# Loading every expert unit of the known blocks as two 2 MB transfers, with a semaphore for each half

## What was changed

The pairs, so far used for units 5 to 16, are used for every unit from 5 on, in the loop and behind it as well. The first half of a unit reports to a new semaphore, `half_in`, and the second to `e_in`. TensorE waits for `half_in` before parts 0 and 1 and for `e_in` before parts 2 and 3; SyncE issues each half when the matching half of the unit before it in the same place has been used.

```diff
-PAIRED = 17
+        half_in = [sem(f"half_in{s}") for s in range(PLACES // 4)]
 def dmas_of(i):
-            return 4 if i in (2, 3, 4) else 0 if i == KEPT else 2 if 5 <= i < PAIRED else 1
+            return 4 if i in (2, 3, 4) else 0 if i == KEPT else 1
 def pair_of_four(i, e, half):
                 sp.dma_start(place_at(4 * (i % 4) + 2 * half, 2),
-                             expert_src(x, of, q)[:, half * 4 * D:(half + 1) * 4 * D]).then_inc(e_in[i % 4], 16)
+                             expert_src(x, of, q)[:, half * 4 * D:(half + 1) * 4 * D]).then_inc((half_in, e_in)[half][i % 4], 16)
             for i in range(5, unrolled):
                 held = i - 8 if i - 4 == KEPT else i - 4
-                if i < PAIRED and i != KEPT:
+                if i != KEPT:
                     for half in range(2):
                         sp.wait_ge(w_used, used(held) - 2 + 2 * half)
                         pair_of_four(i, 0, half)
-                elif i != KEPT:
-                    sp.wait_ge(w_used, used(held))
-                    four(i, 0)
             with sp.Fori(0, trips) as g:
                 for i in range(unrolled, unrolled + 12):
-                    sp.wait_ge(w_used, 4 * LOADS * g + used(i - 4))
-                    four(i, 4 * g)
+                    for half in range(2):
+                        sp.wait_ge(w_used, 4 * LOADS * g + used(i - 4) - 2 + 2 * half)
+                        pair_of_four(i, 4 * g, half)
             for i in range(unrolled + 12 * trips, fours):
-                sp.wait_ge(w_used, used(i - 4))
-                four(i, 0)
+                for half in range(2):
+                    sp.wait_ge(w_used, used(i - 4) - 2 + 2 * half)
+                    pair_of_four(i, 0, half)
 def at(n):          # in fixed_unit(g, j), TensorE
-                    count = sum(dmas_of(j) for j in range(i % 4, i + 1, 4))
-                    pe.wait_ge(e_in[i % 4], 48 * g + 16 * count)
+                    units = range(i % 4, i + 1, 4)
+                    if i < 5:
+                        pe.wait_ge(e_in[i % 4], 16 * sum(dmas_of(j) for j in units))
+                    elif part < 2:
+                        pe.wait_ge(half_in[i % 4], 48 * g + 16 * sum(1 for j in units if j >= 5 and j != KEPT))
+                    else:
+                        pe.wait_ge(e_in[i % 4], 48 * g + 16 * sum(dmas_of(j) for j in units))
```

## What the kernel has to compute

```python
def expert_block(args):
    xb, e = args
    hgu = xb @ w_gate_up[e] + b_gate_up[e]          # w_gate_up[e]: 1024 x 2048, 8 MB
    h_gate, h_up = jnp.split(hgu, 2, axis=-1)
    h_gate = jnp.minimum(h_gate, SWIGLU_LIMIT)
    h_up = jnp.clip(h_up, -SWIGLU_LIMIT, SWIGLU_LIMIT)
    act = h_gate * jax.nn.sigmoid(SWIGLU_ALPHA * h_gate) * (h_up + 1.0)
    return act @ w_down[e] + b_down[e]              # w_down[e]: 1024 x 1024, 4 MB

ys = lax.map(expert_block, (xs, block_e)).reshape(P, D)
out = jax.ops.segment_sum(ys * row_w[:, None], row_tok, num_segments=T + 1)[:T]
```

## Where the time went without the edit

| what | before |
|---|---|
| time, median of three (lowest, highest) | 1296.94 us (1296.41, 1299.07) |
| profiled execution: its own time, its span | 1297.86 us, 1296.1 us |
| TensorE matmul busy | 1247.1 us (96%) |
| VectorE busy | 579.3 us (45%) |
| ScalarE busy | 292.8 us (23%) |
| DMA, whole span | 467.37 MB, mean 361 GB/s |
| granted TensorE clock, mean | 0.996 |
| chain that ended last | PE 67%, DMA 30%, DVE 2%, issue 1% |

### Profiler output for the unedited kernel

How to read it: one execution, slowest core, us unless ns; L and a number is a source line. 1 busy time by engine, 2 the same in 40 slices (tenths; PEclk the granted TensorE clock), 3 DMA queues, 4 the chain that set the end, 5 groups by cost and what they waited for, 6 DMA issues and landing times.

```text
span 1296.1 us, 21325 instructions
## 1 busy us (share of the span) xinstructions
PE 1247.1 (96%) x8627; PEld 703.9 (54%) x8627; DVE 579.3 (45%) x1120; ACT 292.8 (23%) x524; POOL 14.2 (1%) x38
## 2 busy tenths in 40 slices
PE   8999999999999999999999899999999999999996
PEld 8999999999983443334333333333333333333332
DVE  6898999986954232223222222222222222222231
ACT  5453444545641110111101100110011010110011
POOL 1000000000000000000000000000000000000000
PEclk9999999999999999999999999999999999999999
DMA  9554443445899999999999999999999999999995
GB/s 352 201 195 138 178 170 130 161 165 208 309 399 418 426 412 431 422 429 430 434 432 430 434 433 428 434 433 428 436 432 428 435 433 432 430 433 423 429 428 227
DMA packets 30674, 467.37 MB, mean 361 GB/s; under 512 B 4617, under 2 KB 5561, under 8 KB 6827
## 3 DMA queue, kind: packets, MB, share of 16 engines
q1 hardware_dynamic: 30635, 466.82, 86.4%
HBM read 465.17 MB, written 1.64 MB: 360 GB/s over the span
## 4 chain that ended last, share of the span: by engine, by line
PE 67%; DMA 30%; DVE 2%; issue 1%; ACT 0%; DVEq 0%; SPq 0%; POOL 0%; ACTq 0%
PE pb L919 20%; PE pb L650 18%; DMA work<-in_w_gate_up 11%; PE pb L946 10%; DMA work<-in_w_down 7%; DMA split_w<-in_w_gate_up 5%; DMA split_w<-in_w_down 4%; PE pb L976 3%; DMA late_w<-in_w_down 2%; PE pb L869 2%; PE pb L811 2%; PE pb L737 1%; PE pb L739 1%; PE pb L738 1%; PE pb L938 1%; PE pb L591 1%
## 5 line engine op out<-in xcount | busy, mean ns | idle before, releaser
L1818 DVE TENSOR_SCALAR work<-pb 64x512 f32<-64x512 f32 x64 | 43.7, 683 | 521.1 <-PE pb L926 519.9
L919 PE MATMUL pb<-work,ubuf 128*64 128x512 f32 x1024 | 229.3, 600 | 17.3 <-DMA work<-in_w_gate_up 17.3
L650 PE MATMUL pb<-parts,whi 128*128 128x272 f32 (+1 forms) x1248 | 204.1, 285 | 0.0
L650 PEld LDWEIGHTS pb<-parts,whi 128*128 128x128 f32 x1248 | 172.4, 188 | 2.8 <-issue 2.8
L919 PEld LDWEIGHTS pb<-work,ubuf 128*64 128x64 f32 x1024 | 74.6, 138 | 160.0 <-issue 146.1
L1338 DVE TENSOR_TENSOR wlo<-work,whi 128x1024 fp32r<-128x1024 f32 x104 | 126.4, 1222 | 28.4 <-ACT whi L1079 27.5
L1079 ACT ACTIVATE whi<-work 128x1024 fp32r<-128x1024 f32 x104 | 109.9, 1060 | 106.3 <-PE pb L650 84.5
L650 PE MATMUL pb<-parts,wlo 128*128 128x272 f32 (+1 forms) x624 | 126.1, 283 | 0.0
L919 PE MATMUL pb<-split_w,ubuf 128*64 128x512 f32 x544 | 119.8, 593 | 6.5 <-DMA split_w<-in_w_gate_up 6.5
L946 PE MATMUL pb<-work,ubuf 128*64 128x512 f32 x544 | 123.7, 596 | 1.4 <-DMA work<-in_w_down 0.9
L919 PE MATMUL pb<-late_w,ubuf 128*64 128x512 f32 x480 | 105.8, 593 | 7.3 <-DMA late_w<-in_w_gate_up 7.3
(11 more groups left out here) (272 smaller groups left out, 1226.8 us busy)
## 6 DMA issues: line engine op xcount, KB each, us to landing
work<-in_w_gate_up SPq DMA_DIRECT2D x24, 4096.0 KB, 30.7
late_w<-in_w_gate_up SPq DMA_DIRECT2D x12, 4096.0 KB, 30.8
work<-in_w_down SPq DMA_DIRECT2D x11, 4096.0 KB, 29.1
split_w<-in_w_gate_up SPq DMA_DIRECT2D x11, 4096.0 KB, 30.8
work<-in_w_in SPq DMA_DIRECT2D x39, 1024.0 KB, 4.8
work<-in_w_gate_up SPq DMA_DIRECT2D x16, 2048.0 KB, 19.1
split_w<-in_w_down SPq DMA_DIRECT2D x6, 4096.0 KB, 29.1
late_w<-in_w_down SPq DMA_DIRECT2D x6, 4096.0 KB, 28.1
```

Source lines behind the costliest of these rows:

```text
L650: ins = pe.matmul(pb[:, bank + j, 0:TALL - t0], w[:, x, k * UNIT + j * P:k * UNIT + (j + 1) * P], of, start=first and w is whi and of is x ...
L919: ins = pe.matmul(pb[u * SLOTS:(u + 1) * SLOTS, bank, :], xT[:, 2 * i + k, :], w[:, k, u * HID:(u + 1) * HID], start=(i == 0 and k == 0), ...
L1818: dve.tensor_scalar(hg, pb[0:SLOTS, 4 + s, :], LIMIT, None, ALU.min).then_inc(min_rdy, 1)
```

## Timing with the edit

The edit hardly moved the run time (+0.35%).

| | before | after |
|---|---|---|
| median of seven runs each, taken together | 1298.08 us | 1302.44 us |
| lowest, highest | 1296.16, 1299.07 us | 1301.12, 1303.43 us |
| span of the profiled execution | 1296.1 us | 1300.0 us |

The ratio of after to before is 1.0035, with a 95% interval of 1.0025 to 1.0045. At 1298.08 us that is 4.5 us more, between 3.2 and 5.8 us. It is slower by more than the 0.2% that the prediction set as its bound.

The account below looks back on a forecast made before the run. The prediction took the weight stream through full DMA engines as the bound: 285.2 MB at 427 GB/s instead of 431 adds 6.2 us to 1296.9 us, giving 1303.1 us. It predicted 1303 us, range 1297.5 to 1309 us.

Parts of the forecast that it names:

- the 0.2% that the prediction set as its bound: Whole kernel: slower by over 0.2% had 75%, within 0.2% had 17%, faster by over 0.2% had 8%.
- its sum: Units 17 to 84: 285.2 MB take 667.9 us, not 661.7 us; +6.2 us on 1296.9 us gives 1303.1 us.
- What bounds the kernel: From about 430 us on: the weight stream through 16 full DMA engines sets the end, not TensorE.
- an earlier start on a unit: TensorE begins a unit at 2 MB; claimed off the path, since later weights land no sooner.
- an earlier refill: Queue refills a half two steps earlier; claimed off the path, since it already holds about three transfers.
- The direction and the reason: Units 17 to 84: slower, as twice the half-size packets and twice the completion packets are on the path; 75% for over 0.2%.
- the step that failed: Units 17 to 84: twice as many small completion packets are on the path; no separate size given.
- The term that was mis-sized: Full engines move 431 GB/s with 4 MB transfers, 427 GB/s with 2 MB ones; +6.2 us over units 17 to 84.
- The way to the other side: Lower rate belongs to the 1190 us stretch: 431 GB/s stays, TensorE gains 4.9 us once, about 1292 us; over 0.2% faster: 8%.

## Afterwards

### Why the prediction was right, and where its sum was off

**The main cause.** The change cuts each row of a 4 MB unit of weights into two DMA packets of 16 KB in place of one of 32 KB, and the DMA engines, which have no free time in this stretch, spend a fixed time on each packet. This cost 0.23 us in every block of weights (29.37 us and not 29.14) and made the kernel 4.5 us slower. The six forms that were run show it (a completion is the small packet by which an engine reports that its part of a transfer is done):

| units 17 to 84 | large packets in 540 us | completions | us a block | time against before |
|---|---|---|---|---|
| one transfer, 32 KB a row (before) | 7,234 | 900 | 29.14 | 1 |
| two transfers by alternate rows, 32 KB | 7,207 | 1,777 | 29.15 | 0.9997 |
| one transfer, 2 x 16 KB a row | 14,127 | 887 | 29.37 | 1.0033 |
| two transfers by columns, 16 KB, old waits | 14,118 | 1,767 | 29.36 | 1.0042 |
| the change (16 KB, half waits) | 14,123 | 1,768 | 29.37 | 1.0035 |
| four transfers by columns, 8 KB | 27,816 | 3,478 | 29.83 | 1.0119 |

The time follows the second column and not the third. A block has three units of 128 rows, or 24 rows for each of 16 engines. The change adds 24 packets for an engine, and 0.23 us / 24 is 9.6 ns each; four transfers add 72, and 0.69 us / 72 is 9.6 ns each. It is the same for 16 KB and for 8 KB packets, so it is a cost of each packet and not of its bytes. What an engine does in this time stays open: each further packet is also a further jump to another address, and no run separates the two.

**What bounds the kernel: right.** The prediction said that the stream of weights sets the end and that neither an earlier start on a unit nor an earlier refill is on the path. The profile after has the DMA share at 1.00 to 1.01 in every window from 470 to 1275 us, and taking both out again, with the pairs kept, left the time of a block at 29.36 us against 29.37. The time from issue to landing rose from 30.8 to 35.1 us although a transfer was halved. Transfers were issued into a queue that was nearly always full anyway. The one exception is small and was not foreseen: from 515 to 520 us, where the first of the units that the change cuts are queued, the DMA share was 0.92 before and 1.01 after. Compared with the run that had the pairs but neither the earlier start nor the earlier refill, the change moved 0.17 MB more from 505 to 530 us, 0.4 us of the stream, and in the times of the kernels this does not show (ratios to before 1.0035 and 1.0042, with intervals that overlap). TensorE has slack: before the change one group of its gate_up matmuls took 8.79 us and not 7.09 (at 891 us): after a wait of 2.0 us it ran in part at 1.2 GHz and not at 2.4 (granted clock 0.64 from 891.6 to 895.0 us). The landings of weights kept their pace all the same. (The prediction put its idle time at 5 to 7 us in 90; the windows from 650 to 1190 us have 4.4 to 6.8.)

**The direction and the reason: half of the reason was right.** The prediction laid the cost on twice as many packets of half the size, together with twice as many completions. The packets are the cost. That the completions are on the path as well was the step that failed: they have no cost that shows. Doubled alone, by loading alternate rows, they left the kernel at 1297.10 us against 1297.32 us and a block at 29.15 us against 29.14, so the three further completions of an engine in a block cost some 0.01 us together, where the 24 data packets cost 0.23. The Trainium skill's page DMA: Bandwidth & Descriptors, section Anatomy of one DMA — SWDGE (gpsimd) path, says of the write that ends a transfer: "The trn2 sem-write bubble is tiny (~1 cycle)". The section describes transfers issued from GpSimd, and here SyncE issues them; the run agrees, with 29.15 us a block against 29.14.

**The term that was mis-sized.** The sum took 431 GB/s for 4 MB and 427 GB/s for 2 MB transfers, the second from 80 us at the end of the trace, and got 6.2 us. The time from block to block gives the rates more sharply: 12.583 MB in 29.14 us are 431.8 GB/s, and in 29.37 us they are 428.4 GB/s. For 285.2 MB that is 660.5 and 665.7 us, 5.2 us. The measured 4.5 us (3.2 to 5.8) holds it; the traced spans differ by 3.9 us. The 0.4 us of the earlier refill may be part of the rest, which was not settled. That the sum came so near was partly luck. A rate from a short window counts some packets in and some out at its edges: one packet of 16 KB on each of 16 engines is 0.26 MB, which is 3 GB/s in 80 us, and 1 GB/s is worth 1.5 us of the time. The two stretches from which 427 was read, at 470 and at 1190 us, gave 426 and 428 in the profile after.

**The way to the other side: did not come.** The prediction gave 1292 us if the lower rate belonged to its stretch of the trace and not to the size of transfers. The rate fell in the middle of the trace as soon as rows were cut there (from 431 to 429 GB/s at 740 to 830 us), and the half unit of earlier TensorE work left no gain behind the last wait: from its end to the end of the kernel it was 53.6 us before and after.

### What to carry to other kernels

Before a transfer is cut, see in the windows whether the DMA engines have free time; if their share is 1.00, look at the bytes of one packet, that is of one unbroken run in a row, and not at the bytes of the transfer. A cut that leaves the rows whole and still spans all partitions costs no DMA time (1297.10 us against 1297.32 us here), while a cut of the columns costs about 9.6 ns of an engine for each further packet. But the first kind lets only a consumer begin earlier that can use every second partition: the matmuls here read all 128, so for them the cut must go by columns, and its price must be set against what the earlier start is worth. Here that was nothing. A semaphore for each half shortens the longest wait (2.0 to 1.5 us here) and gains nothing where the rate at which the weights arrive sets the end.

### What the runs showed of the hardware that was not expected

Two transfers of 64 neighbouring partitions each ran at 210 GB/s, against 432 GB/s for two transfers of every second partition, with the same 32 KB rows and the same number of transfers; the kernel took 1995.02 us (1925.48 us in its fastest run) and 1297.10 us. The engines showed as busy in both, so a full share doesn't say that the engines work at their best rate. The Trainium skill's page SBUF — State Buffer, section Door 1: The DMA port swizzle, states that partitions 0 to 63 reach only 8 of 16 ports and partitions 64 to 127 the other 8. By that rule each transfer has half the ports, and the traces agree: 210 is 49% of 432, and the fall was gone when both transfers reached over all 128 partitions. The two transfers of a unit were issued together, and still the rate stayed at that of half the ports.
